# Low parts of the second expert table made by VectorE and GpSimd in turn

## The edit

VectorE makes the low parts of the even tiles, GpSimd those of the odd ones, each with its own counter. GpSimd's gathers are no longer one loop: three are started at first, and then those of each slot stand behind that slot's subtraction, in program order. TensorE and the weight loads wait on the counter of the tile's parity.

```diff
--- before.py
+++ after.py
@@ -2117,8 +2117,8 @@
     w_in, w_base = g["W_IN"], 8 * KT + 8 * (NQ + NK)
     z_in, g_in, v_in = m.sems("z_in", Z_RING), m.sems("g_in", 2), g["V_GOT"]
     (gg_free, gt_ready, hi_ready, lo_ready, used, a_ready, bh_ready, bl_ready, ya_ready, bank_free, vr_free,
-     cleared) = (m.sem(x) for x in (
-        "gg_free gt_ready hi_ready lo_ready used a_ready bh_ready bl_ready ya_ready bank_free vr_free cleared").split())
+     cleared, lo_pool) = (m.sem(x) for x in (
+        "gg_free gt_ready hi_ready lo_ready used a_ready bh_ready bl_ready ya_ready bank_free vr_free cleared lo_pool").split())
     NV = 8 * NG
 
     with nc.Block() as block:
@@ -2144,7 +2144,7 @@
             load_gates(2)
             for v in range(NV):
                 if v + 2 < NV:
-                    sp.wait_ge(lo_ready, v + 1)
+                    sp.wait_ge((lo_ready, lo_pool)[v % 2], v // 2 + 1)
                     sp.dma_start(WR[:, v % 2, :], io["peer_v"][v + 2]).then_inc(w_in[v % 2], 16)
                 if JG + Z_RING + v < NK:
                     load_z(JG + Z_RING + v)
@@ -2155,7 +2155,7 @@
         def _(pe):
             def v_tile(gi, par, c):
 
-                pe.wait_ge(lo_ready, 16 * gi + (8 * par + c + 1))
+                pe.wait_ge((lo_ready, lo_pool)[c % 2], 8 * gi + (4 * par + c // 2 + 1))
                 for ct in range(2):
                     pe.wait_ge(bank_free, 32 * gi + (16 * par + 2 * c + ct + 1))
                     for j in range(JG):
@@ -2216,11 +2216,22 @@
 
         @block.gpsimd
         def _(pool):
-            for j in range(PICKS):
+            def fetch(j):
                 if j >= ROW_RING:
                     pool.wait_ge(vr_free, j - ROW_RING + 1)
                 pool.indirect_dma_start(VR[:, j % ROW_RING, :], None, io["v_rows"],
                                         bass.IndirectOffsetOnAxis(EI[:, j:j + 1], 0)).then_inc(v_in[j % ROW_RING], 16)
+
+            for j in range(ROW_RING):
+                fetch(j)
+            for v in range(NV):
+                if v % 2:
+                    pool.wait_ge(hi_ready, v + 1)
+                    nc.gpsimd.tensor_tensor(r32(WL[:, v % 2]), WR[:, v % 2], WH[:, v % 2],
+                                            ALU.subtract).then_inc(lo_pool, 1)
+                for j in range(PICKS * v // NV, PICKS * (v + 1) // NV):
+                    if j + ROW_RING < PICKS:
+                        fetch(j + ROW_RING)
             for k in range(ROW_RING):
                 pool.wait_ge(v_in[k], 16 * len(range(k, PICKS, ROW_RING)))
 
@@ -2273,7 +2284,7 @@
                 if a:
                     rest(a - 1)
             for v in range(NV):
-                if v + 1 < NV:
+                if v + 1 < NV and v % 2:
                     low(v + 1)
                 if JG + v < NK:
                     rest(JG + v)
```

## The computation

```python
def _peer(h, w_q, sub_keys, peer_u, peer_v):      # N_EXPERTS = 128*128, D_MODEL = 2048, 544 tokens
    ...
        gate = jax.nn.softmax(sv, axis=-1).astype(xb.dtype)
        act = jax.nn.gelu(jnp.einsum('thkd,td->thk', peer_u[e], xb))
        return jnp.einsum('thk,thkd->td', gate * act, peer_v[e])
```

## The kernel as it stood

| | us |
|---|---|
| median of 3 runs | 4565.97 |
| the profiled execution | 4564.38 (span 4562.8) |
| TensorE matmuls busy | 4075.6 (89%) |
| VectorE busy | 3069.4 (67%) |
| ScalarE busy | 1463.0 (32%) |
| GpSimd busy | 1460.9 (32%) |

### One profiled run, no edit

The page is one execution under the profiler, slowest core; times in us unless marked ns, Lnnn a source line. Parts: engine busy times, 40 slices in busy tenths (PEclk is TensorE's granted clock), DMA queues, the critical chain, the costliest instruction groups (busy, mean ns, idle before and its releaser), DMA issues. The chain is left out here.

```text
span 4562.8 us, 72503 instructions
## 1 busy us (share of the span) xinstructions
PE 4075.6 (89%) x29289; PEld 3845.3 (84%) x29289; DVE 3069.4 (67%) x3942; ACT 1463.0 (32%) x2056; POOL 1460.9 (32%) x775
## 2 busy tenths in 40 slices
PE   5896889889889867897999999999997999999997
PEld 4896777777777756896999999999997999999996
DVE  2563453554554553324998788888877999999996
ACT  1343221221221211214223444444433443444333
POOL 0332212212212211001345444444442443444441
PEclk6998888888888867898999999999998999999998
DMA  8221122222222111422234999999998999999994
GB/s 356 81 86 60 68 73 75 74 74 75 74 74 75 64 53 61 171 74 78 84 113 159 351 378 382 381 372 384 388 386 312 377 389 373 381 370 387 373 355 176
DMA packets 214283, 982.51 MB, mean 215 GB/s; under 512 B 21952, under 2 KB 101952, under 8 KB 106560
## 3 DMA queue, kind: packets, MB, share of 16 engines
q1 hardware_dynamic: 92256, 524.19, 30.1%
q0 software_dynamic: 57984, 409.37, 22.9%
q10 hardware_dynamic: 63840, 46.15, 3.1%
HBM read 917.54 MB, written 62.09 MB: 215 GB/s over the span
## 5 line engine op out<-in xcount | busy, mean ns | idle before, releaser
L93 PE MATMUL PS<-first_HH,tail_WH 128*128 128x352 f32 (+1 forms) x3072 | 974.3, 317 | 65.3 <-DVE first_HL L1691 32.8
L95 PE MATMUL PS<-first_HH,tail_WL 128*128 128x352 f32 (+1 forms) x3072 | 958.0, 312 | 0.0
L94 PE MATMUL PS<-first_HL,tail_WH 128*128 128x352 f32 (+1 forms) x3072 | 956.9, 312 | 0.0
L93 PE MATMUL PS<-dn_BH,tail_WH 128*128 128x352 f32 x2048 | 669.3, 327 | 38.4 <-DVE dn_BL L2246 24.4
L95 PE MATMUL PS<-dn_BH,tail_WL 128*128 128x352 f32 x2048 | 661.2, 323 | 0.0
L94 PE MATMUL PS<-dn_BL,tail_WH 128*128 128x352 f32 x2048 | 659.3, 322 | 0.0
L93 PEld LDWEIGHTS PS<-first_HH,tail_WH 128*128 128x128 f32 x3072 | 582.7, 190 | 71.7 <-issue 28.5
L2222 POOL DMA_INDIRECT dn_VR<-in_v_rows,tail_EI x192 | 432.5, 2253 | 605.6 <-DVEq L2265 567.7
L94 PEld LDWEIGHTS PS<-first_HL,tail_WH 128*128 128x128 f32 x3072 | 584.1, 190 | 0.5
L1991 POOL DMA_INDIRECT up_UR<-in_u_rows,tail_EI x192 | 420.9, 2192 | 506.2 <-DVEq L2081 487.4
L95 PEld LDWEIGHTS PS<-first_HH,tail_WL 128*128 128x128 f32 x3072 | 582.0, 189 | 0.0
(11 more groups left out here) (400 smaller groups left out, 7762.6 us busy)
## 6 DMA issues: line engine op xcount, KB each, us to landing
tail_WR<-in_peer_u SPq DMA_DIRECT2D x128, 1024.0 KB, 9.2
tail_WR<-in_peer_v SPq DMA_DIRECT2D x128, 1024.0 KB, 8.0
mix_RING<-in_w_ada SPq DMA_DIRECT2D x88, 1024.0 KB, 4.8
mix_RING<-in_w_in SPq DMA_DIRECT2D x38, 1024.0 KB, 4.8
tmp_z<-up_ZB ACTq DMA_DIRECT2D x128, 176.0 KB, 8.4
tmp_gd<-up_STG ACTq DMA_DIRECT2D x22, 1024.0 KB, 19.9
dn_GG<-tmp_gd SPq DMA_DIRECT2D x16, 1408.0 KB, 10.3
dn_ZI<-tmp_z SPq DMA_DIRECT2D x128, 176.0 KB, 6.2
```

The source lines that it names most:

```text
L93: nc.tensor.matmul(out, r32(wh), r32(xh), start=first, stop=False)
L94: nc.tensor.matmul(out, r32(wh), r32(xl), start=False, stop=False)
L95: return nc.tensor.matmul(out, r32(wl), r32(xh), start=False, stop=last)
```

## Forecast, written ahead of the run

TensorE's matmuls and VectorE were taken to bound the kernel together. A new chain of waits adding 3.2 us to each of 64 pairs gave 205 us, so 4770 us, 8 times in 10 between 4690 and 4870.

## Timing with the edit

Change in run time: +8.7%.

The changed kernel takes 4960.71 us (median of 4 runs, 4950.4 to 4966.18) against 4560.52 us before, both in the same session: a ratio of 1.0867 (95% interval 1.0846 to 1.0888), about 400 us slower. The predicted time was 4770 us with a range up to 4870.

A forecast was written before the change was run, and what follows sets the result against it.

The forecast's parts named there:

- the direction and the chain: Odd tiles: GpSimd's subtraction waits behind the even slot's gather, that behind VectorE's row, that behind TensorE's finished tile; slower, chance 0.90.
- at most about 38.4 us could be gained: TensorE's idle time ahead of its first product in the whole stage, nearly all that sparing VectorE can buy, under 1%.
- a pair 3.2 us longer: Two pairs followed through the chain took 17.4 and 20.0 us, mean 18.7, against 15.48 before.
- first term: Even tile: VectorE's row starts 0.8 us in, GpSimd's subtraction ends at 9.4, TensorE wanted it at 7.74: least stall 1.7 us.
- every second row come later: VectorE's next low part waits for ScalarE, then two rows (4.8 us) follow, pushing the next single row later.
- the predicted 205 us: Whole stage: 3.2 us more a pair over 64 pairs, giving 4771 us.
- second term: TensorE's granted clock can add to the loss, 0.87 in an earlier stretch; it sets the upper end of the range.

## Review

### Why the prediction was wrong: right chain, two links too short

The words used here: a slot is the work that goes with one tile of the table, and a pair is an even and an odd tile. A row is VectorE's multiply-add of one fetched row of the table, after which its buffer is free for the next gather. `rest` is VectorE's subtraction that makes the low part of an activation.

**The main cause.** The changed kernel is 400 us slower (4960.71 against 4560.52) because GpSimd's subtraction of an odd tile stands behind a gather in program order, the gather waits for VectorE's row of the even slot, and that row comes late in the slot. TensorE stalls 4.4 us a pair (282.6 us over 64 pairs), and after each stall looked at its granted clock is 0.50 for 3 to 6 us. With only the subtraction moved ahead of that gather the kernel took 4700.32 us: 260 of the 400 us are the order. The other 134 us (by the ratio to the old kernel run beside it) show when the order is mended: a VectorE instruction with two SBUF inputs that meets GpSimd's subtraction does not finish before it (a row takes 6.22 us instead of 2.35), and VectorE gains nothing from the work it gave away. With half of GpSimd's subtraction left out as well, 4578.96 us were measured.

**Right: the direction and the chain.** The prediction said slower with chance 0.90, and named this chain from TensorE over VectorE's row and the gather to GpSimd's subtraction; only ScalarE's part in it was missing. It also said that at most about 38.4 us could be gained, as TensorE was nearly always busy. But it made a pair 3.2 us longer, 18.7 us, where the stage shows 21.9 against 15.9 before, 6.1 us longer. Two steps of its count failed.

**Wrong, first term: when the row starts.** The prediction let VectorE's row start 0.8 us after TensorE starts the even tile, read off the old timeline. From there it counted 9.4 us to the end of GpSimd's subtraction, a stall of at least 1.7 us. In the changed kernel the row starts 3.64 us after (4025.50 against 4021.86), the subtraction ends 12.08 us after (4033.94), and the stall is 4.57 us. The gather (1.25 us) and the subtraction (4.53 us) had nearly the lengths that were predicted. The collection and the row stand behind `rest`, which needs ScalarE's 0.48 us high part of an activation, and ScalarE does that behind the 1.92 us high part of the weight tile, which in turn waits for TensorE. In the old kernel VectorE was so far behind that this result was always ready; its `rest` had 0.1 us of idle time in front of it in the whole stage. Once VectorE has time to spare it arrives early and waits: 202.7 us in the changed kernel between 3520 and 4880. With ScalarE's small part moved forward in seven of eight slots the kernel took 4828.53 us, so this link costs about 132 us, with the 44.5 us that the clock gave back. The prediction did let every second row come later, but because VectorE would still be busy with two rows. In the trace VectorE is through with them and with what follows at 4021.19, before TensorE even starts the even tile, so the part of the predicted 205 us that came from this rested on a wait that is not there.

**Wrong, second term: the clock.** The prediction let it only set the upper end of the range. It is in every pair: between the fifth pair and the sixtieth every odd tile took 9.4 to 10.6 us and every even one 7.8 to 7.9. In one pair the odd tile takes 9.47 us (4012.39 to 4021.86) because the granted clock was 0.50 in the first two microseconds and 0.66 in the next two. Over the stage this is the part of the 400 us that is not TensorE's idle time: idle ahead of the first products rose by 266 us, which leaves 135 us, and TensorE's busy time rose by 131.5 us (4207.1 against 4075.6). The odd tile lies on the chain, so a slower matmul there shortens no stall. The links of one pair, from the end of one of GpSimd's subtractions (4012.26) to the end of the next (4033.94): start and tile 9.60, ScalarE 2.34 until `rest` starts, `rest` and collection 1.30, row 2.35, hand-over 0.29, gather 1.27, subtraction 4.53, sum 21.68 us. The pair after it had 22.66.

**Missing, and off the path here: the shared path to SBUF.** VectorE's subtraction took 4.45 us on average instead of 2.29. It begins at 4009.75, GpSimd's ends at 4012.26, and it ends at 4014.42, 2.16 us after, nearly its usual length of 2.29: as if it had waited and then run. The Trainium skill says this in "SBUF — State Buffer", section "Who interferes with whom": a VectorE instruction with two SBUF inputs contends with a GpSimd instruction that reads SBUF, and the one that comes second blocks until the first is done. The traces of this case agree, in the changed kernel, in the kernel with the order mended (row 6.22 us instead of 2.35) and in the old kernel with an unneeded subtraction added on GpSimd (two rows 7.96 us instead of 4.82). But in the changed kernel it seems to cost next to nothing: with half of VectorE's subtraction left out, which makes it 1.07 us shorter, it still took 4950.16 us, and VectorE, which waits 3.01 us for ScalarE later in the pair, only waited longer. No run took the hold itself away. The stretched instruction is the most striking row of the page, and not the cause of the 400 us.

**Why the better order did not make it faster than before.** With the subtraction ahead of the gather, VectorE's subtractions fell from 292.7 to 147.8 us and its rows grew from 451.1 to 667.6. Giving away 2.29 us of work per pair stretched the rows by 3.4 us a pair on average, and by 3.87 in the pair looked at. GpSimd needs 4.5 us for what VectorE does in 2.29, and holds VectorE for most of it. The Trainium skill, "GPSIMD Engine Reference", section "Performance versus the Vector engine", gives 2293 ns on VectorE and 4497 ns on GpSimd for a `tensor_tensor` add of 2048 fp32 columns. The traces here agree, with medians of 2286 and 4524 ns for a subtraction of that size. With the order mended and half of GpSimd's subtraction left out, the kernel took 4578.96 us, ratio 1.0024 (1.0008 to 1.004): even then it was not faster than before.

**What stays open.** The 134 us that remained after mending the order are, on TensorE, 98 us more of waiting and 38 us of slower matmuls, and on VectorE they match 131 us of longer rows and waits. Whether they come from the held rows alone was not separated from GpSimd's subtraction being ready late: leaving half of it out removes both. The three causes (order, ScalarE's place in it, clock) overlap, so their prices do not add up to 400. Whether GpSimd's subtraction placed ahead of the odd slot's gathers too would do better was not tried.

### What to carry to other kernels

Before work is moved to another engine, write down what stands in front of it in that engine's program order, and follow each wait to its source until the loop closes; a wait with no idle time in the old trace can appear once the engine behind it speeds up. Then add the clock to a loop that leaves TensorE idle for several microseconds: here it was a third of the loss. And GpSimd is no free helper for VectorE: where both take two inputs from SBUF, a subtraction of 4.5 us on GpSimd took 3.4 us a pair from VectorE's rows to save 2.29.

### What the runs showed of the hardware that was not expected

- A held VectorE instruction is shown in the profile as a long one, not as idle time: 4.67 us for a subtraction of 2.29, 6.22 for a row of 2.35. The idle columns stay empty. What tells it from slow work is its end, 2.16 us after the end of GpSimd's instruction for full columns and 1.10 us for half of them.
- GpSimd's instruction is hardly touched when it comes first: 4.53 us on average beside VectorE's subtractions, 4.59 us beside its rows with the order mended, and 4.65 in the first table's stage before the change. When it comes second it is held too: the 63 unneeded subtractions added to the old kernel took 3.60 to 5.69 us, and 57 of them, begun while a row was running, ended 3.46 to 3.59 us after that row. The profile's starts do not quite tell who was first: with the order mended and half the subtraction left out, a `rest` that began 0.40 us ahead of GpSimd's subtraction took 3.19 us instead of 0.52.
- Issuing one gather from GpSimd took 0.94 us with VectorE idle (4021.59 in the changed kernel) and 3.00 us while VectorE did a row (4018.28). The length is set by VectorE: a gather that began during a VectorE instruction with two SBUF inputs ended 0.81 to 0.84 us after that instruction, in all 433 such cases of the old kernel, the changed one and the one with the order mended. The mean over all 192 fell from 2253 ns before to 1725 ns after. No run was made for this alone.
- After a stall of 4.5 us TensorE's granted clock was 0.50 for 3 to 6 us. After stalls of 2.2 to 2.4 us it differed from pair to pair. With the order mended, the tile that started at 3887.3 after a stall of 2.17 us ran at 1.00, 48 matmuls in 7.70 us, and the one that started at 3905.1 after a stall of 2.25 us at 0.82 on average, 48 in 9.30 us. What decides between the two is not shown.
